# A hybrid decoder layer on eight cores: every third low part of the weight slots moves from VectorE to GpSimd

### Which function is being tuned?

```python
def reference(x, ...):
    h = _rms(x, ln_mix_g[l])
    proj = h @ w_in[l]
    (gq, gk, gv, ga, gr, sq, sk, sv, nq, ..., ngate, mgate) = jnp.split(proj, split_pts, axis=-1)
    o_gla = _gla(gq, gk, gv, ga, gr, gla_w_a2[l], gla_b_a[l], gla_norm_g[l])
    o_sb = _stick_breaking(sq, sk, sv)
    o_nsa = _nsa(nq, ...)
    g_a, g_b, g_c = jnp.split(jax.nn.sigmoid(mgate), N_BRANCHES, axis=-1)
    merged = (g_a * (o_gla @ w_br_gla[l]) + g_b * (o_sb @ w_br_sb[l])
              + g_c * (o_nsa @ w_br_nsa[l]))
    x = x + merged @ w_out[l]
    h = _rms(x, ln_mlp_g[l])
    x = x + jnp.square(jax.nn.relu(h @ w_up[l])) @ w_down[l]
    return x
```

### What does the change do?

From the stick-breaking branch to the end, the low part of every slot whose number is a multiple of three is made by GpSimd instead of VectorE: slots 66 to 87 in the branch (8 of 24) and 90 to 159 behind it (24 of 71). GpSimd takes them in the order of the slots, each after the high part of its slot; VectorE skips them where it came to them before. Nothing else is changed.

```diff
@@ -379,6 +379,9 @@
+        def low_by_pool(s):
+            return s % 3 == 0
+
         def block_slots(name, before, ahead):
@@ -1654,6 +1657,12 @@
+            @block.gpsimd
+            def _(pool):
+                for s in splits:
+                    if low_by_pool(s):
+                        low(pool, s)
+
@@ -1813,7 +1822,8 @@
                     if s < N:
                         front(s)
                     for s_ in mg_splits[s]:
-                        low(dve, s_)
+                        if not low_by_pool(s_):
+                            low(dve, s_)
@@ -1955,7 +1971,7 @@
                 def split(n):
                     for _ in range(n):
                         s = next(todo, None)
-                        if s is not None:
+                        if s is not None and not low_by_pool(s):
                             low(dve, s)
```

### What did one profiled run look like?

One profiled execution on the slowest core, in us unless ns is written; L12 is line 12 of the kernel. 1 busy time (PEld: TensorE's weight loads), 2 busy tenths in 40 slices (PEclk: granted clock), 3 DMA queues, 4 the chain that ended last, 5 costly groups with the idle time before them and its releaser, 6 DMA issues.

```text
span 563.6 us, 7007 instructions; the slowest of 8 cores (558.5 to 563.6 us)
## 1 busy us (share of the span) xinstructions
PE 525.6 (93%) x2637; PEld 427.2 (76%) x2637; DVE 358.5 (64%) x459; ACT 304.3 (54%) x430; POOL 108.6 (19%) x56
## 2 busy tenths in 40 slices
PE   1999997899999999999999999989898898999997
PEld 1998865676887888777787878678687677788886
DVE  3945798332342913936364456516999898999993
ACT  4915882726220233242152447667786858888881
POOL 1000000000000946656333116881000000000000
PEclk9999999799999999999899999998999979999999
DMA  8950625397421521322051218856597989999980
GB/s 211 326 192 2 185 77 169 109 349 271 143 83 39 140 75 61 131 76 74 1 164 61 76 50 242 272 183 197 158 324 247 265 260 306 313 336 331 316 308 37
DMA packets 30605, 100.89 MB, mean 179 GB/s; under 512 B 5787, under 2 KB 6043, under 8 KB 30572
## 3 DMA queue, kind: packets, MB, share of 16 engines
q1 hardware_dynamic: 30572, 100.45, 56.2%
HBM read 98.79 MB, written 0.60 MB: 176 GB/s over the span
## 4 chain that ended last, share of the span: by engine, by line
PE 41%; DVE 9%; ACT 4%; issue 2%; ACTq 0%; DVEq 0%
PE bank L289 27%; DVE wl L266 5%; PE bank L1413 4%; PE bank L1398 2%; PE bank L1372 1%; ACT wh L254 1%; PE bank L1374 1%; PE bank L1664 1%; PE bank L1376 1%; PE bank L1688 1%; PE bank L1885 1%; DVE ssp L1784 1%; ACT pT L1474 1%; ACT sB L1496 0%; DVE mtmp L1974 0%
## 5 line engine op out<-in xcount | busy, mean ns | idle before, releaser
L254 ACT CAST wh<-stage 128x1024 fp32r<-128x1024 f32 (+1 forms) x144 | 147.0, 1045 | 72.2 <-PE bank L289 56.7
L266 DVE TENSOR_TENSOR wl<-stage,wh 128x1024 fp32r<-128x1024 f32 (+1 forms) x128 | 151.4, 1214 | 53.1 <-ACT wh L254 51.6
L289 PE MATMUL bank<-wh,hH 128*128 128x512 f32 (+2 forms) x272 | 109.9, 404 | 16.5 <-DVE hL L819 11.5
L289 PE MATMUL bank<-wl,hH 128*128 128x512 f32 (+2 forms) x272 | 104.7, 385 | 0.0
L289 PE MATMUL bank<-wh,hL 128*128 128x512 f32 (+2 forms) x272 | 104.5, 384 | 0.0
L266 POOL TENSOR_TENSOR wl<-stage,wh 128x1024 fp32r<-128x1024 f32 x32 | 77.6, 2439 | 37.5 <-ACT wh L254 36.4
L252 POOL TENSOR_TENSOR wh<-stage,one 128x1024 fp32r<-128x1024 f32 x15 | 29.1, 1940 | 236.3 <-POOLq L516 181.4
L289 PEld LDWEIGHTS bank<-wh,hH 128*128 128x128 f32 x272 | 52.9, 194 | 28.4 <-DVE hL L819 11.5
L289 PEld LDWEIGHTS bank<-wl,hH 128*128 128x128 f32 x272 | 52.6, 193 | 9.2
L289 PEld LDWEIGHTS bank<-wh,hL 128*128 128x128 f32 x272 | 53.2, 195 | 6.8
L289 PE MATMUL bank<-hH,wh 128*128 128x512 f32 x128 | 51.4, 402 | 0.0
(11 more groups left out here) (316 smaller groups left out, 849.5 us busy)
## 6 DMA issues: line engine op xcount, KB each, us to landing
stage<-w_up SPq DMA_DIRECT2D x32, 512.0 KB, 8.4
stage<-w_down SPq DMA_DIRECT2D x32, 512.0 KB, 12.1
stage<-w_mg SPq DMA_DIRECT2D x24, 512.0 KB, 5.0
xt<-xt SPq DMA_DIRECT2D x8, 512.0 KB, 11.9
stage<-w_gv SPq DMA_DIRECT2D x8, 512.0 KB, 10.2
stage<-w_gk SPq DMA_DIRECT2D x8, 512.0 KB, 7.8
stage<-w_sk SPq DMA_DIRECT2D x8, 512.0 KB, 3.4
stage<-w_sv SPq DMA_DIRECT2D x8, 512.0 KB, 3.5
```

The source lines that it names most:

```text
L254: ins = eng.copy(dst, src)
L266: eng.tensor_tensor(WL[x_.part][:, :, 0:n], staged(x_), WH[x_.part][:, :, 0:n].bitcast(F32), ALU.subtract).then_inc(w_low[x_.part], 1)
L289: last = pe.matmul(dst, lhs, rhs, start=(j == 0 and n == 0), stop=(j == g.nslots - 1 and n == 5))
```

### How long did it take before?

| | before |
|---|---|
| median of 3 runs | 564.14 us (562.9 to 564.69) |
| the profiled execution's own time | 565.43 us |
| its span, slowest core | 563.6 us |
| spans of the eight cores | 558.5 to 563.6 us |
| busy, whole span: TensorE, VectorE, ScalarE, GpSimd | 93%, 64%, 54%, 19% |
| busy in 400 to 420 us: TensorE, VectorE, ScalarE | 18.81, 19.55, 16.66 us of 20 |
| busy in 440 to 460 us: the same | 17.16, 17.70, 14.24 us of 20 |
| busy in 500 to 520 us: the same | 20.00, 19.16, 15.86 us of 20 |
| GpSimd from 400 us to the end | 0.00 us |

### Faster or slower?

Run time went up by 3.3%.

The changed kernel takes 583.73 us (median of 4 runs) against 564.41 us for the kernel before on the same chip. The ratio is 1.0327, with a 95% interval of 1.0287 to 1.0368: the changed kernel took 581.06 to 584.87 us, the kernel before 562.9 to 564.84 us. It is slower by about 18.5 us; the forecast was 574 us with a range up to 583. The profiled execution took 584.87 us, its cores 573.2 to 583.0 us.

The account below looks back on a forecast made before the run. The prediction saw two close limits, VectorE (nearly nine tenths busy) and, in the MLP, TensorE. MLP +6, branch +4 and merge +1 us made about +11 us, less some overlap: 574 us, between 566 and 583.

Parts of the forecast that it names:

- That the two exclude each other: Where low parts move: VectorE's low parts read two SBUF tiles, so they and GpSimd's subtractions should not run side by side.
- The exclusive time of eight slots, 12.9 us: MLP: 5.33 x 1.22 + 2.67 x 2.39 = 12.9 us of exclusive time, against TensorE's 11.35 us; before 9.8 us.
- The MLP's net loss, +6 us: MLP: eight groups lose 1.5 to 2 us each, 12 to 16 us; the low parts' lead absorbs around 8 us.
- The branch, +4 us: Stick-breaking branch: eight swaps cost at most 9.4 us of VectorE's chain; half hides behind PSUM operations and TensorE.
- The merge, +1 us: Merge: swapped low parts inside its serial chain wait up to 2.4 us, counted as +1 us.
- The other way, 560.5 us if the engines did not wait for each other: Merge to second norm: full-size operations share without waiting, VectorE's chain loses three low parts (3.6 us); faster given 0.08.

### Why the direction was right and the size too small

**Main cause.** The kernel became 18.5 us slower because a GpSimd subtraction and a VectorE operation with two operands in SBUF did not run at the same time; whichever started first held the other for its whole length. So the change took 1.22 us from VectorE and gave it a wait of up to 2.4 us. From the stick-breaking branch to the end, 63 low parts on VectorE now hold it for 115.7 us, where 95 held it for 112.0 us. Two kernels show that this is the loss. With 32 GpSimd subtractions of the same shape of which nobody used the result, added to a kernel that was otherwise the one before, the time rose from 564.3 to 603.1 us. With the moved low parts replaced by GpSimd fills of the same length, which read nothing, it was 560.4 us, 4 us below the kernel before, and no VectorE low part was over 1.23 us. The Trainium skill says this in SBUF — State Buffer, section "SBUF: two separate sides": the pair of ports that the two engines share is "an **exclusive lock**, not a bandwidth split", and a VectorE operation with two SBUF inputs is held up only by a GpSimd operation that reads SBUF. Both halves agree with the traces here: 3.45 us instead of 1.22 beside a reading GpSimd, 1.22 us beside a filling one.

**That the two exclude each other: right.** The prediction read it from one-column operations of the sparse attention that took 1.96 us instead of 0.16 and ended with GpSimd's. At full size it is the same: GpSimd's 2.40 us from 451.82 us hold a low part that ends at 455.30 us, 1.08 us after.

**The exclusive time of eight slots, 12.9 us: right.** In the last five groups between two `u` (the squared hidden block, which VectorE makes once per eight slots), the changed kernel takes 64.9 us (501.02 to 565.88 us), 12.97 us for eight slots; before it was TensorE's 11.3 us. That is 1.7 us per group, within the 1.5 to 2 us that the prediction named; the single groups vary from 10.1 to 16.3 us.

**The MLP's net loss, +6 us: wrong, it was 10.6 us.** This is the step that failed. The prediction charged the MLP's eight groups of eight slots with 12 to 16 us, let the low parts' lead of about six slots absorb 8, and put TensorE's clock at nothing. In fact five full groups lost 8.5 us, the stretch in front of the first `u` 2.2 us and the two groups in between 0.3 us, 11.0 in all; after the last `u` only 0.4 us came back, not 8. TensorE's rows of the profiled core show where it went; the shares are added up from the starts of its matmuls, an estimate that accounts for some 10.3 of the 10.6 us:

- About 1.4 us: the second half of the second norm (`xn`) took 2.12 instead of 0.69 us beside a GpSimd subtraction, and TensorE started 2.18 us behind its start instead of 0.75.
- About 5.9 us: from there to the end TensorE stood still for some 6.6 us, before for 0.8. It also waits for `u` and for its low part `uL`, which stand in the same VectorE queue as the low parts of the slots: the last `u` had its input at 559.2 us and started at 565.9 us, and TensorE stood still for 3.4 us though it could have used two more slots.
- About 3 us: after two of the stops, 4.0 us for `xn` and 3.4 us for the last `u`, the granted clock was low for 3 to 4 us, which cost 1.3 to 1.7 us each time. After the last one it was 0.66 in the mean from 566 to 571 us, and the last 48 matmuls took 12.25 us, not 10.92. Before the change the stop for `xn` was 1.8 us, and the clock behind it stayed at 1.00.

Giving `u` a better place in the queue brought little back: it cut the wait for `u` from 4.4 to 1.7 us, added one of 2.1 us for `uL`, and made the kernel 1.4 us faster in the medians (586.0 against 587.4 us). Why so little of the lead is used is only argued: a high part may start only when TensorE has used the slot seven before it, so a stop of TensorE stops the supply as well. No run changed the number of pairs.

**The branch, +4 us: right in kind, too small.** It was 4.7 us, and 5.6 us in the whole time with the branch changed alone (569.9 against 564.3 us). Besides the low parts, the softplus steps are held: the rounding of the softplus (`sspH`) takes 0.95 us in the mean (0.43 before) and the subtraction behind it (`sspL`) 0.95 us (0.69 before). Half of the exclusive time was to hide behind PSUM operations and TensorE; about half did (eight exchanges of 1.17 us make 9.4 us at most, 4.7 were lost).

**The merge, +1 us: too small, it was 2.4 us.** The prediction counted one wait of 2.4 us in part. Three VectorE operations of its serial chain were held: a low part to 3.45 us, the sum of the gated branches (`merged`) to 2.12 us (0.69 before), and a low part right ahead of `xn` to 3.15 us. That is 5.6 us together, against the 3.6 us of low parts saved. With merge and MLP changed alone, the merge lost 3.8 us.

**The other way, 560.5 us if the engines did not wait for each other: the right price for the wrong case.** The kernel in which GpSimd only fills took 560.4 us. So the gain that was looked for is there, some 4 us, all in front of the MLP; in the MLP it is nothing, as TensorE sets the pace. The agreement to 0.1 us is luck: the prediction took 3.6 us for the merge alone, and it came as 1.7 us in the branch and 2.1 in the merge. The changed kernel spends this gain and 18.5 us more.

In sum 4.7 + 2.4 + 10.6 us, unrounded 17.8 us in the stages, against the 11 us of the prediction. The upper end of its range of 566 to 583 us lies within the measured 581.1 to 584.9 us.

### What carries over to other kernels?

Before work moves from VectorE to GpSimd, look in the trace for a VectorE operation on two SBUF operands that ran beside a GpSimd one: if a short one ends exactly when GpSimd's does, the two share one budget, and the sum is exclusive time per group (count x VectorE ns + count x GpSimd ns) against the pace of the engine that should set it. A slower engine inside such a budget makes the total worse with each operation moved, here by 1.17 us of exclusive time each. Do not set a buffer's lead off against a loss that comes back in every group: a lead is spent once, and other waits in the same queue can reach TensorE before it is used up. And where a delay makes TensorE stop for longer than before, price the clock behind the stop too, here at least 1.3 us each time.

### What did the runs show of the hardware?

That GpSimd's fills do not hold a VectorE subtraction at all was not expected to be so clean: 62 low parts between 1,214 and 1,228 ns beside 96 fills. A VectorE rounding copy is another matter, even beside a fill. VectorE's and GpSimd's timelines of the kernel with the fills:

```profile
424.03 1.04 DVE L1816 CAST sspH<-ssp 128x512 fp32r<-128x512 f32 x1
```

```profile
423.84 2.13 POOL L391 MEMSET wl<- 128x1024 f32 x2 [5.87 <-ACT wh L254]
```

It took 1.04 us where 0.43 is usual. This is one meeting. The Trainium skill says in SBUF — State Buffer, section "Who interferes with whom", that a VectorE copy or cast in a two-port mode contends with GpSimd, and it does not ask there that GpSimd reads. This row agrees with it if the rounding copy runs in such a mode, which no row here shows.

TensorE's clock after its 3.4 us stop at the end of the changed kernel (windows; the column behind GpSimd's is the granted clock, 1.00 being 2.4 GHz, and the matmuls of 0.63 us in place of 0.39 stand for the 1.2 GHz level):

```profile
556.00:563.00 7.00, 6.92 (x31) 5.29 (x30) 7.00 (x5) 6.13 (x7) 4.25 (x2) 1.00 0.40 164
566.00:571.00 5.00, 4.33 (x14) 3.58 (x15) 4.62 (x5) 1.34 (x2) 0.00 (x0) 0.66 0.01 3
572.00:578.00 6.00, 6.00 (x28) 4.99 (x27) 0.69 (x1) 0.00 (x0) 1.77 (x1) 1.00 0.00 0
```

A stop of 3.4 us so cost 1.3 us more (12.25 against 10.92 us for 48 matmuls). It is not the only one. TensorE's wait for `xn` was, before and then changed:

```profile
PE bank L1877 <- DVE n2xn L1990: 1.8, 1, 1.8
PE bank L1893 <- DVE n2xn L2006: 4.0, 1, 4.0
```

Behind the 1.8 us the granted clock was 1.00 and the first 24 matmuls took 5.6 us; behind the 4.0 us it was 0.55 and 0.60 in the first two stretches of 2 us, and they took 6.9 us. After the stops of 1.0 and 1.3 us in the MLP it stayed at 1.00.
